# A decoder step on eight cores: convolution taps and tile sums on GpSimd, and memory units, stores and key sums in another order

**Profile.** One profiled execution on the slowest core, in us unless ns is written; L12 is line 12 of the kernel. 1 busy time (PEld: TensorE's weight loads), 2 busy tenths in 40 slices (PEclk: granted clock), 3 DMA queues, 4 the chain that ended last, 5 costly groups with the idle time before them and its releaser, 6 DMA issues.

```text
span 888.2 us, 13465 instructions; the slowest of 8 cores (877.0 to 888.2 us)
## 1 busy us (share of the span) xinstructions
PE 837.7 (94%) x5554; PEld 780.7 (88%) x5554; DVE 390.5 (44%) x888; ACT 269.7 (30%) x522; POOL 167.1 (19%) x106
## 2 busy tenths in 40 slices
PE   4897999999989799999999999999999998999996
PEld 4686888889987668998999999999997978999995
DVE  1848981000125574226234445106996253455501
ACT  3815411122023334133233333103234422333410
POOL 4523922123011222003001000303424010000000
PEclk9898999999999989699999999999999998999999
DMA  8922631116056432597277877875657886888860
GB/s 253 325 87 58 180 90 54 48 34 188 1 127 174 130 108 90 167 332 262 74 228 232 268 263 228 248 238 162 186 187 189 257 271 205 279 294 294 291 236 25
DMA packets 44012, 163.52 MB, mean 184 GB/s; under 512 B 5136, under 2 KB 6192, under 8 KB 42160
## 3 DMA queue, kind: packets, MB, share of 16 engines
q1 hardware_dynamic: 39936, 144.31, 51.9%
q0 software_dynamic: 4016, 18.37, 6.6%
HBM read 156.43 MB, written 6.22 MB: 183 GB/s over the span
## 4 chain that ended last, share of the span: by engine, by line
PE 81%; DMA 7%; DVE 6%; ACT 2%; issue 1%; SPq 1%; POOL 0%; DVEq 0%; POOLq 0%; ACTq 0%
PE ps L726 36%; PE ps L690 10%; PE ps L1080 10%; DMA pgk<-in_ck,pt 5%; PE ps L768 5%; PE ps L642 4%; PE ps L661 4%; PE ps L622 3%; DMA xk<-in_xk 2%; PE ps L940 1%; PE ps L1099 1%; DVE cmv L1511 1%; PE ps L1000 1%; DVE ps L1514 1%; PE ps L711 1%
## 5 line engine op out<-in xcount | busy, mean ns | idle before, releaser
L726 PE MATMUL ps<-Hn,raw_wl 128*128 128x164 f32 (+1 forms) x832 | 113.2, 294 | 0.0
L726 PE MATMUL ps<-Hn,raw 128*128 128x164 f32 (+1 forms) x832 | 111.3, 294 | 0.0
L726 PEld LDWEIGHTS ps<-Hn,raw_wl 128*128 128x128 f32 x832 | 110.1, 190 | 1.1 <-issue 0.4
L726 PEld LDWEIGHTS ps<-Hn,raw 128*128 128x128 f32 x832 | 109.1, 190 | 0.6 <-issue 0.4
L477 POOL TENSOR_TENSOR wl<-raw,wh 128x1024 fp32r<-128x1024 f32 x32 | 80.8, 2538 | 126.7 <-ACT wh L1136 126.7
L1136 ACT ACTIVATE frow<-U,prm 128x164 f32<-128x164 f32 (+1 forms) x88 | 44.8, 510 | 99.9 <-DVE U L1511 99.6
L1511 DVE TENSOR_TENSOR U<-ps,rst_n 128x164 f32<-128x164 f32 (+1 forms) x88 | 27.4, 312 | 90.0 <-PE ps L726 90.0
L1511 DVE TENSOR_TENSOR X<-ps,X 128x164 f32<-128x164 f32 (+1 forms) x40 | 12.6, 315 | 122.1 <-PE ps L1080 75.0
L1514 DVE SCALAR_TENSOR_TENSOR frow<-U,prm,frow 128x164 f32<-128x164 f32 (+1 forms) x176 | 53.5, 365 | 0.0
L690 PE MATMUL ps<-wh,xh 128*128 128x512 f32 x128 | 50.7, 396 | 0.0
L690 PE MATMUL ps<-wh,xl 128*128 128x512 f32 x128 | 50.6, 395 | 0.0
(11 more groups left out here) (278 smaller groups left out, 1452.6 us busy)
## 6 DMA issues: line engine op xcount, KB each, us to landing
raw<-in_wts SPq DMA_DIRECT2D x140, 512.0 KB, 4.8
raw_wl<-in_wts SPq DMA_DIRECT2D x96, 512.0 KB, 5.0
raw_wh<-in_wts SPq DMA_DIRECT2D x24, 512.0 KB, 4.6
xk<-in_xk SPq DMA_DIRECT2D x4, 1026.0 KB, 14.8
out_mk<-mkT POOLq DMA_DIRECT2D x2, 1024.0 KB, 9.1
out_mv<-mv POOLq DMA_DIRECT2D x2, 1024.0 KB, 9.8
cmk<-in_cmk POOLq DMA_DIRECT2D x2, 1024.0 KB, 10.0
cmv<-in_cmv POOLq DMA_DIRECT2D x2, 1024.0 KB, 10.8
```

The lines of the kernel that those rows point to most:

```text
L726: ins = mm(ps[:, bank(t), 0:n], w[:, k * P:(k + 1) * P], rhs(k), start=k == 0, stop=k == KC - 1)
```

**Timings so far.**

- time, median of 3 runs: 891.48 us (887.59 to 892.16)
- the profiled execution's own time: 889.98 us
- its span, slowest core: 888.2 us (cores: 877.0 to 888.2)
- granted clock of TensorE, mean of a core: 0.969 to 0.975
- TensorE busy: 837.7 us (94%)
- VectorE busy: 390.5 us (44%)
- ScalarE busy: 269.7 us (30%)
- GpSimd busy: 167.1 us (19%)
- mean DMA rate: 184 GB/s

**Task.**

```python
def conformer_conv(h, buf, w1, b1, dw, dwb, ln_g, ln_b, w2, b2):
    a, gt = jnp.split(h @ w1 + b1, 2, axis=-1)
    u = a * jax.nn.sigmoid(gt)
    full = jnp.concatenate([buf.astype(u.dtype), u], axis=1)
    c = layernorm(causal_dwconv(full, dw) + dwb, ln_g, ln_b)   # 31 taps per feature
    return jax.nn.silu(c) @ w2 + b2, full[:, -(CONV_W - 1):]

mk = (mem_prompt @ xa_wk[l]).reshape(bp, N_MEM, H_X, HD_X)     # units 0 to 7 of mem0, mem1
mv = (mem_prompt @ xa_wv[l]).reshape(bp, N_MEM, H_X, HD_X)     # units 8 to 15
xp = xp + cross_attn(rmsnorm(xp, g_cross[l]), mk, mv, xa_wq[l], xa_wo[l])
past_k = gather_pages(cache_sb_k[e], page_table)               # 8 pages of keys, 8 of values
k = rotary(rk.reshape(b, t, H_RET, DK_RET), pos) * (DK_RET ** -0.5)
```

**Change tried.** PE_TAPS goes from 6 to 3, and GpSimd makes six taps of each tile: one product of six windows with six weights, then three adds; VectorE adds the result to its own 20 taps. GpSimd also sums the convolution's tiles for the layer norm as they come, and makes the sample's taps, which VectorE made before. The mask of the gate is read from PSUM. The squares are added in halves on VectorE before TensorE sums them. Unit 14 of mem1 moves from ahead of w2 into the second cross attention, where unit 15 is already; unit 15 moves one step later. The two stores of the new keys come behind the page gathers. In the first layer the sums of the squared inputs come inside the last unit of the retention keys, ScalarE evicts memory keys earlier, and `weighed(3)` stands between the two row sums. The diff, cut:

```diff
...
-PE_TAPS = 6
+PE_TAPS = 3
+POOL_TAPS = 6
 DIAG_RING = 4
...
     else:
-        STREAM.append(("mem1", LAST_MEM))
+        STREAM += [("mem1", _c) for _c in range(LATE_MEM, 2 * KC)]
     STREAM += [(f"wo{_l}", _c) for _c in range(KC)]
...
                 STREAM.append(("mem1", 5 + CONV_MEM.index(_c)))
-        STREAM += [("mem1", _c) for _c in range(10, LAST_MEM)]
+        STREAM += [("mem1", _c) for _c in range(10, LATE_MEM)]
         STREAM += [("w2", _c) for _c in range(KC)]
...
-            pool.wait_ge(ss("sk_ev"), H)
-            store(o["sbk"][:, :, 0:2], kT[:, :, 0:2])
-            store(o["sbk"][:, :, 2:2 + P], kT[:, :, XC - P:XC])
             pool.wait_ge(ss("pt_rows"), 1)
...
                         bounds_check=NPAGES * P - 1, oob_is_err=False).then_inc(ss(f"ld_pg{n}"), 16)
+            pool.wait_ge(ss("sk_ev"), H)
+            store(o["sbk"][:, :, 0:2], kT[:, :, 0:2])
+            store(o["sbk"][:, :, 2:2 + P], kT[:, :, XC - P:XC])
             pool.wait_ge(ss("wide_ev"), len(TARGETS))
...
+            steps = [0]
+            def step(ins):
+                ins.then_inc(ss("pool_step"), 1)
+                steps[0] += 1
+                pool.wait_ge(ss("pool_step"), steps[0])
+            def tap_sums(c):
+                pool.wait_ge(ss("c_u"), c + 1)
+                if c:
+                    pool.wait_ge(ss("c_pl"), c)
+                if c >= 2:
+                    pool.wait_ge(ss("c_o"), c - 1)
+                at = PE_TAPS + 2
+                u = uc[:, c, 4 + at:4 + at + W1 - 2]
+                windows = bass.AP(u.tensor, u.offset, [u.ap[0], [1, POOL_TAPS], [1, W1 - 2]])
+                step(pool.tensor_tensor(
+                    ptap[:, :, :], windows,
+                    taps[:, c, 3 + at:3 + at + POOL_TAPS].unsqueeze(2).broadcast_to((P, POOL_TAPS, W1 - 2)), ALU.mult))
+                step(pool.tensor_tensor(ptap[:, 0:3, :], ptap[:, 0:3, :], ptap[:, 3:6, :], ALU.add))
+                step(pool.tensor_tensor(ptap[:, 0, :], ptap[:, 0, :], ptap[:, 1, :], ALU.add))
+                pool.tensor_tensor(pacc[:, c % 2, :], ptap[:, 0, :], ptap[:, 2, :], ALU.add).then_inc(ss("c_pl"), 1)
+                if c >= 3:
+                    tile_sum(c - 2)
+            def tile_sum(c):
+                held = cvo[:, 0, 2:W1] if c == 1 else lacc[:, 2:W1]
+                step(pool.tensor_tensor(lacc[:, 2:W1], held, cvo[:, c, 2:W1], ALU.add))
+            def sample_taps():
+                params = prm[:, PCOL["cf"]:PCOL["cf"] + KC * CFP].rearrange("p (c t) -> p c t", t=CFP)
+                pool.wait_ge(ss("ld_us"), 16)
+                pool.memset(cvo[:, :, 1:2], 0.0)
+                step(pool.tensor_copy(us[:, :, W_CONV - 1:W_CONV], uc[:, :, 0:1]))
+                step(pool.tensor_tensor(usj[:, :, :], us[:, :, :], params[:, :, 3:3 + W_CONV], ALU.mult))
+                for n, other in ((15, 16), (8, 8), (4, 4), (2, 2), (1, 1)):
+                    step(pool.tensor_tensor(usj[:, :, 0:n], usj[:, :, 0:n], usj[:, :, other:other + n], ALU.add))
+                pool.tensor_tensor(cvo[:, :, 0:1], usj[:, :, 0:1], params[:, :, 2:3], ALU.add).then_inc(ss("c_s"), 1)
             for c in range(DIAG_RING):
...
             load(us[:, :, :], a["stc"], "ld_us")
+            tap_sums(0)
             for c in range(DIAG_RING, KC):
                 lo("mem1", c + 1)
+                tap_sums(c - 3)
                 diagonals(c)
...
                 lo("mem1", c)
+                tap_sums(c - 4)
+            sample_taps()
+            pool.wait_ge(ss("c_o"), KC - 1)
+            pool.tensor_tensor(lacc[:, 2:W1], lacc[:, 2:W1], cvo[:, KC - 2, 2:W1], ALU.add).then_inc(ss("l_acc"), 1)
             pool.wait_ge(ss("c_pe"), KC)
...
             load(cmk[:, :, :], a["cmk"][1], "ld_cmk")
-            pool.wait_ge(ss("c_us"), 1)
             pool.dma_start(o["cvs"], us[:, :, :]).then_inc(ss("stored_c"), 16)
-            pool.wait_ge(ss("c_o"), KC + 1)
+            pool.wait_ge(ss("c_o"), KC)
             pool.dma_start(o["cvp"], uc[:, :, W0 - (W_CONV - 1):W0]).then_inc(ss("stored_c"), 16)
-            for c in range(13, 15):
-                lo("mem1", c)
+            lo("mem1", 13)
             done(pool, "w2", 3)
             load(cmv[:, :, :], a["cmv"][1], "ld_cmv")
-            lo("mem1", 15)
+            lo("mem1", LATE_MEM)
+            lo("mem1", LATE_MEM + 1)
             pool.wait_ge(ss("mk_ev"), 2 * KC)
...
                             ins.then_inc(ss("wide_done"), 1)
+                    if kk == 3 and n < 2:
+                        squares(n)
                 ins.then_inc(ss("split_used"), 1)
...
-            def squares(n_pass, kk):
-                if kk == 2:
+            def squares(n):
+                if n == 0:
                     pe.wait_ge(ss("ld_con"), 16)
...
                     ins.then_inc(ss("x_sum"), 1)
-                elif kk == 3:
+                else:
                     pe.wait_ge(ss("x_rt"), 1)
...
-            token_major("rk", squares)
+            token_major("rk")
...
                 mm(ps[:, bank(t), :], ones, rows[:, n, :], start=True, stop=True).then_inc(tile_done, 1)
-            weighed(3)
+                if n == 0:
+                    weighed(3)
...
                 turned(0)
-                fill(0 if l == 0 else LAST_MEM, 1)
+                fill(LATE_MEM if l else 0, 1)
                 pe.wait_ge(ss("xs_z"), l + 1)
...
                 ins.then_inc(ss("xs_t"), 1)
-                if l == 0:
-                    fill(1, 1)
+                fill(LATE_MEM + 1 if l else 1, 1)
                 turned(1)
...
+                pe.wait_ge(ss("x_pt0"), 2 * l + 2)
                 if l:
                     pe.wait_ge(ss("mv_ev"), 5)
-                pe.wait_ge(ss("x_pt0"), 2 * l + 2)
                 pe.wait_ge(ss("x_pt1"), 2 * l + 2)
...
                         ins.then_inc(ss("x_o"), 1)
-                    if i == 2:
+                    if i == 0:
                         pe.wait_ge(ss("xs_p"), l + 1)
...
-            for c in range(KC):
-                pe.wait_ge(ss("c_o"), KC if c < KC - 1 else KC + 1)
-                ins = mm(ps[:, 2, 0:W1], ones, cvo[:, c, :], start=c == 0, stop=c == KC - 1)
+            pe.wait_ge(ss("l_acc"), 1)
+            pe.wait_ge(ss("l_two"), 1)
+            mm(ps[:, 2, 0:W1], ones, lacc[:, :], start=True, stop=False)
+            pe.wait_ge(ss("c_s"), 1)
+            pe.wait_ge(ss("c_o"), KC)
+            mm(ps[:, 2, 0:W1], ones, cvo[:, KC - 1, :], start=False, stop=True).then_inc(ss("l_sum"), 1)
+            fill(12, 1)
+            pe.wait_ge(ss("l_add"), 1)
+            for c in range(KC // 2):
+                ins = mm(ps[:, 3, 0:W1], ones, sqn[:, c, 0:W1], start=c == 0, stop=c == KC // 2 - 1)
             ins.then_inc(ss("l_sum"), 1)
-            fill(12, 2)
-            for c in range(KC):
-                pe.wait_ge(ss("l_sq"), c // 4 + 1)
-                ins = mm(ps[:, 3, 0:W1], ones, sqn[:, c, 0:W1], start=c == 0, stop=c == KC - 1)
-            ins.then_inc(ss("l_sum"), 1)
-            fill(14, 1)
+            fill(13, 1)
             for c in range(KC):
...
                 hi("rk", i)
-                for c in (2 * i, 2 * i + 1):
-                    square_x(c)
-                    if c < MEM_FIRST:
+                square_x(2 * i)
+                square_x(2 * i + 1)
+                if i == 0:
+                    for c in range(MEM_FIRST):
                         memory_out(0, c)
...
             hi("mem0", MEM_FIRST + 2)
+            hi("mem0", MEM_FIRST + 3)
+            memory_out(0, MEM_FIRST)
+            memory_out(0, MEM_FIRST + 1)
...
                 if c % 2:
-                    memory_out(0, MEM_FIRST + c // 2)
-                    hi("mem0", MEM_FIRST + 3 + c // 2)
-            for c in range(MEM_FIRST + 6, 2 * KC):
+                    if c < 4:
+                        memory_out(0, MEM_FIRST + 2 + c // 2)
+                    hi("mem0", MEM_FIRST + 4 + c // 2)
+            for c in range(MEM_FIRST + 7, 2 * KC):
                 memory_out(0, c - 3)
...
                 if l:
-                    hi("mem1", LAST_MEM)
+                    hi("mem1", LATE_MEM)
+                    hi("mem1", LATE_MEM + 1)
                 if l == 0:
...
                 fn(sqn[:, 4 * i:4 * i + 4, 0:W1], cvo[:, 4 * i:4 * i + 4, :], ACT.Square, ss("l_sq"), scale=D ** -0.5)
-            hi("mem1", 14)
             act.wait_ge(ss("l_sum"), 2)
...
                 if l:
-                    dve.wait_ge(ss("split_used"), SPLIT_NO["mem1", LAST_MEM] + 1)
+                    dve.wait_ge(ss("split_used"), SPLIT_NO["mem1", LATE_MEM + 1] + 1)
                     tt(mv[:, :, 512:D], ps[:, 0:2, :], mv[:, :, 512:D], ALU.add, ss("mv_ev"))
...
                 freed(dve, "w1", 2 * c + 1)
-                tt(uc[:, c, 0:2 + HALO0], uc[:, c, 0:2 + HALO0], mask[:, 0:2 + HALO0], ALU.mult, ss("c_u"))
-            def sample_taps():
-                params = prm[:, cf:cf + KC * CFP].rearrange("p (c t) -> p c t", t=CFP)
```

(51 more changed lines are left out.)

**Estimate beforehand.** TensorE, busy 94% of the span, was taken to set the time by its work or its few long waits. Terms of 4.4 + 3.5 + 3 + 1 + 8 = 20 us off 891.5 gave 872 us, range 863 to 883.

**After the run.** Change in run time: -2.7%.

The changed kernel takes 867.1 us (865.65 to 868.31, 4 runs) where the kernel before takes 890.5 us: ratio 0.9733, 95% interval 0.9702 to 0.9763, 23.4 us less. The profiled execution took 865.65 us, its slowest core spans 863.9 us, and the spans of the eight cores run from 853.1 to 863.9 us. TensorE is busy 826.9 us (96%), VectorE 388.7, ScalarE 270.5, GpSimd 192.2 us.

What follows compares the result with a forecast made beforehand.

Steps and rivals of the forecast that it cites:

- The start: First layer, key sums and value units: earlier evictions and row sums remove one TensorE wait and shorten another, 4.4 and 3.5 us.
- the key sums' wait: First layer: TensorE's 4.4 us wait for ScalarE to evict the fourth memory key should go, as evictions come earlier.
- units 6 and 7 in the second wait: First layer: these units fill TensorE's 6.2 us wait for an eviction, a shorter one stays ahead of unit 8; 3.5 us.
- The page gathers: TensorE's 7.8 us wait for sums behind the key pages: gathers no longer stand behind two stores; 3 us.
- The weighed values between the two row sums: First layer: placing the weighed values between the two row sums gives 1 us.
- The convolution with unit 14: Convolution: fewer TensorE taps and sum products, unit 14 moved into the cross attention; net 8 us.
- the taps: Convolution: three of six taps leave TensorE, 0.67 us each channel, 5.4 us in all.
- the sums: Convolution: sums of tiles go from 16 products to 6 at 0.22 us, 2.2 us less.
- its way to a slower kernel: Convolution: GpSimd and VectorE hold each other up, 13 us of GpSimd a channel, kernel near 900 us; slower: 0.05.
- The cross attention's chain grows by 1.5 us for unit 14: Cross attention: unit 14 moves 2.8 us of work there, and its chain grows by about 1.5 us.

**Why the prediction was right.**

The forecast was 872 us, in the range of 863 to 883, with 20 us to gain; the kernel takes 867.1 us, 23.4 less. Most terms of the sum hold; that of the convolution was too large, that of the page gathers too small, and the total is near because these misses and what was left out partly cancel. The main cause of the outcome is the first layer: reordered evictions and sums at the start, and two stores moved behind the page gathers. With the start alone put back the kernel took 872.8 us (ratio to before 0.9827 against 0.9733 for the whole change, 8.4 us of 890); with the stores alone put back the ratio was 0.9819, 7.7 us. With the convolution and units 14 and 15 alone as before the kernel still took 868.8 us (0.9781), so they carry 4.3 us.

- *The start, 7.9 us (4.4 for the key sums' wait, 3.5 for units 6 and 7 in the second wait): right in sum, not in its parts.* Up to the end of the value units the stages give 8.1 us in the median core, and lose them again with the old order. Of the first wait 0.9 us at most is left in any core (five cores wait 0.3 to 2.1 us later in the key sums), and gone with it is what the clock cost behind it, which the forecast put at nothing. Behind that wait the granted clock was 0.50 (over 32.3 to 36.0 us), and twelve products of the key sums took 4.55 us where the next twelve took 2.96:

```profile
32.32 2.08 PE L661 MATMUL ps<-wh,xh 128*128 128x512 f32 x4 [4.42 <-ACT mkT L1136]
34.19 4.55 PE L661 MATMUL ps<-wl,xh 128*128 128x512 f32 x12
38.58 2.96 PE L661 MATMUL ps<-wh,xl 128*128 128x512 f32 x12
```

  By these rows I estimate 2.6 us lost to the clock, 1.0 for the four products and 1.6 for the twelve. The second wait did not vanish, it moved: the products of units 6 and 7 now run through, and TensorE waits 4.6 us ahead of the first value unit, for ScalarE to scale the last keys. That is 1.7 us won of the 3.5. So the first wait was worth more than its length and the second only half of what was forecast, and that they add up to the forecast is luck. The clock's share of the second wait moved with it. In the kernel before, the granted clock was 0.50, the level of 1.2 GHz, for the 5 us behind the wait of 6.24 us, and unit 6 ran in them:

```profile
80.21 2.05 PE L622 MATMUL ps<-mh,wh 128*128 128x256 f32 x8 [6.24 <-ACT mkT L1136]
...
85.46 1.13 PE L622 MATMUL ps<-mh,wh 128*128 128x256 f32 x8
```

and after, it is 0.50 for the 5 us behind the wait of 4.55 us, and the first value unit runs in them:

```profile
76.25 2.05 PE L696 MATMUL ps<-wh,mh 128*128 128x512 f32 x4 [4.55 <-ACT rkt L1192]
...
81.51 1.12 PE L696 MATMUL ps<-wh,mh 128*128 128x512 f32 x4
```

- *The page gathers, 3 us: right in mechanism, too small.* The stage that ends with the suffix sums behind the pages fell by 5.2 us in the median core. The sum took 1.5 us for the issue of the two stores and as much for their bytes. The first gather is indeed issued 1.5 us earlier, but from issue to landing it took 11.0 to 16.8 us in the eight cores before (median 13.9) and 7.5 to 12.0 after (10.3). That is 3.6 us less, and 5.1 with the issue. And the metric is the slowest core: before, this stage differed between cores by 4.6 us (57.3 to 61.9), after by 1.1 (52.6 to 53.7), so the slowest core gained more than the median one; in it and three others TensorE had also waited 2.7 to 3.7 us for late weights in this stage, which one core does after, for 0.5 us. With only a 4 KB store ahead of the gathers the stage stayed at 52.3 to 53.0 us, so it is the 256 KB store that cost. The Trainium skill, page DMA: Bandwidth & Descriptors, section Two DMAs through the same engine are not ordered, states that within one queue of one DMA engine descriptors start in order; by that rule the gathers' reads start behind the store's. The runs agree: the first gather took 13.3 us in the median core with both stores put back, 10.6 with the small one alone ahead.
- *The weighed values between the two row sums, 1 us: the wait is gone, the size is open.* Before, TensorE waited 1.6 us for ScalarE ahead of the row sums (L866) in all eight cores, and after the change in none:

```profile
PE ps L866 <- ACT rgb L1136: 1.6, 1, 1.6
```

  That stage fell by 1.6 us, but after the change it lies between 36.0 and 38.9 us from core to core, with the granted clock (1.00 on a core at 36.0, 0.93 on one at 38.8), and no run put this step back alone, so the size is not settled.
- *The convolution with unit 14, 8 us: the step that was mis-sized.* Its own terms, 5.4 us for the taps, 2.2 for the sums and 2.8 for unit 14 less 1.5 in the cross attention, add up to 8.9. It is worth about 4.3 us: so by the times, and so by the stages (5.7 in the three of the convolution, less 1.4 in the cross attention). The tile of 8.6 us lost its 0.67 us as forecast, 5.4 us in all, and GpSimd kept up.

  The miss is the tail behind the last taps: 5.0 us of TensorE's work went out of it (the sums and unit 14), and it shortened by 0.2 us, from 20.2 to 20.0. TensorE waited 1.9 us there for GpSimd's sum of the tiles and 2.3 us for VectorE's add of GpSimd's taps. The forecast priced that add at 0.3 us; with both operands in SBUF it took 0.99 us in the mean: 0.3 to 0.4 us in the first three tiles, 0.85 to 1.4 in the next four, 2.34 in the last, and on the slowest core it ended each time 0.14 to 0.16 us behind the GpSimd operation that had begun before it. Added to a partial sum in PSUM it took 0.3 us in all eight tiles and the mean's last product came 2.1 us sooner, but the add of the squares, both operands in SBUF too, then took 3.48 us; with TensorE summing the squares as well the tail was 1.5 us shorter than in the changed kernel. The Trainium skill, page SBUF — State Buffer, section Who interferes with whom, says that a VectorE instruction with two inputs in SBUF contends with a GpSimd instruction that reads SBUF and that one with at most one such input, outside the two-port modes, does not. The trace agrees with both halves: 193 ns for the mask against 745, 292 ns against 988 for an add of 130 columns.

  A part of the miss has another cause: the six products of the mean that went (1.3 us) stood where TensorE waits for VectorE's last tile anyway. Even with the add at 0.3 us TensorE waited 1.9 and 0.2 us there, and from the last taps to the last product of the mean it took 9.2 us against 9.5 before; no run shortened VectorE's chain to that tile. The forecast had seen that the two engines hold each other up in the mask's 745 ns, and used it for its way to a slower kernel and not for the sum. That way to slower, 13 us of GpSimd's time a tile, did not come: the chain took 7.9 us a tile. (By its own terms, 37 us lost and 11.9 won in the first layer, it would have ended near 917 us, not 900.)
- *The cross attention's chain grows by 1.5 us for unit 14: right.* With unit 14 there the stage took 56.1 us in six cores, without it 54.7 in all eight, with the same mean granted clock of 0.97: 1.4 us. Two cores of the changed kernel kept their clock (1.00) and took 55.3 us.
- *Left out of the sum:* the sample's probabilities are turned two steps earlier in both cross attentions; the first took 1.1 us less, and the second, with units 14 and 15 as before, 1.2 us less (54.7 against 55.9). No run put this step back alone. And the clock took about 1.7 us back in each feed-forward stage of the median core.

**What to carry to other kernels.**

Look at waits of the busiest engine for an in-order engine that holds a finished result behind work that is itself waiting; bringing such evictions forward, with the sums they wait beside, was worth 8 us here. Count with such a wait what the clock costs behind it. In a chain of dependent gathers on one queue, look at what is queued ahead of the first: here a 256 KB store cost 4 us and a 4 KB one nothing that shows, and stores that nobody reads can go last. When VectorE and GpSimd work side by side, price every VectorE operation with two SBUF operands at up to the length of the GpSimd operation beside it, and turn it so that one operand is in PSUM: but follow the chain to the next such operation before counting the gain. Work taken off an engine is worth nothing where that engine then waits for another one.

**What the runs showed of the hardware.**

A wait can be paid a second time, in the clock behind it: the wait of 4.42 us at the start took about 2.6 us more in this way. Such a loss also came where the waits were short. From wo0 to the first down product the stage took 116.5 or 118.1 us (once 118.0), nothing between, in every core of the kernel before, of the changed one and of the four with the start, the stores or the convolution put back or the taps added in PSUM: 118.1 in three cores before, in seven after. The difference sits behind the cross attention with its short idle times. Here are two cores of the changed kernel over 10 us that begin at the same point of the work, 1.85 us ahead of the first wo0 product (columns: busy time and instructions of each engine, TensorE's first, then the granted clock, DMA share, GB/s), with the row of the first 16 wo0 products. Core 5:

```profile
410.00:420.00 10.00, 9.73 (x61) 9.64 (x61) 0.66 (x2) 1.76 (x6) 0.00 (x0) 0.83 0.25 62
411.85 3.97 PE L781 MATMUL ps<-O,raw_wl 128*128 128x164 f32 x16 [0.27 <-ACT O L1192]
```

and core 2:

```profile
405.90:415.90 10.00, 9.72 (x73) 9.64 (x73) 1.22 (x4) 2.42 (x8) 0.00 (x0) 1.00 0.36 107
407.74 2.49 PE L781 MATMUL ps<-O,raw_wl 128*128 128x164 f32 x16 [0.28 <-ACT O L1192]
```

Both were busy 9.7 us and idle 0.3 us ahead of wo0, and one did 61 matmul instructions while the other did 73; the same 16 products took 3.97 us and 2.49 us. Which cores lose it changed from run to run of unlike kernels on the same chip; what decides it stays open. The Trainium skill, page TensorE: Matmul & The Clock Gate, Part 1, says that the array's clock has two levels, 1.2 and 2.4 GHz, and is set by how busy the engine has been; the trace agrees where the wait was 6.24 us, with a granted clock of 0.50 behind it, and does not show why one core lost its clock here and the other did not.
